# A decoder layer with 32 experts: an fp32 gather, conditioning folded into router and gather, a last expert in pieces, and five extra TensorE products between router and experts

## The chip, the cores and the metric

The kernel runs on one core of one Trainium2 chip. The metric is the device time of one execution in microseconds. Three executions of the kernel before took 1200.47, 1199.97 and 1198.20 us (median 1199.97). The rows come from a further, profiled execution.

## What is computed

One layer on 256 tokens of width 1024, all in fp32. `LN` is layer normalisation without gain and bias, `ada` is a row of 6 x 1024 numbers from the condition `c`.

```
ada = silu(c) @ W_ada + b_ada -> shift1, scale1, gate1, shift2, scale2, gate2
u    = LN(x) * (1 + scale1) + shift1
proj = u @ w_in -> pool channels | q | k | v | two branch gates
mix  = (sigmoid(g_P) * pool branch + sigmoid(g_A) * attention branch) @ w_o
x    = LN(alpha * x + (1 + gate1) * mix) * ln1_g + ln1_b
u2   = LN(x) * (1 + scale2) + shift2
logits = u2 @ w_router + b_router          # 32 experts
top 4 of 32, softmax over the four -> weight of each (token, expert)
expert e: g = min(u2 @ wg + bg, 7), up = clip(u2 @ wu + bu, -7, 7)
          h = g * sigmoid(1.702 g) * (up + 1);   y = h @ wd + bd
ffn  = sum over the four chosen experts of weight * y
x    = LN(alpha * x + (1 + gate2) * ffn) * ln2_g + ln2_b
```

## The kernel before

Tokens stand in two tiles of 128 (`NT` = 2), features in eight tiles of 128 (`KT` = 8). Each engine has a program written out by hand; semaphores tie them. The order of the work is the order of these programs.

**Weights and SyncE.** SyncE issues nearly all weight loads. `ring` holds eight slots of 2 MB. The front part (`FRONT`) streams `w_ada`, `w_in`, `w_attn_out`, `w_pool_out` and `w_o` through six of them. An expert is six units of 2 MB: gate 0 and 1, up 0 and 1, down 0 and 1. As slots come free the first eight units are loaded, and two extra units (units 8 and 9, which are the up units of the second expert, read from `extra_tiles`) go into tiles that the norm, the rows and `x_tok` leave: L424 when `u2` is written, L426 when `gate2_halves` is, L428 when the bf16 parts of `u2` are, L430 when `x_tok` has been seeded into PSUM. After that each load waits until TensorE has used the unit that held its slot (`pe_unit_used`): L440 in the first turn, L445 in the loop of seven more turns of four experts.

**The front on TensorE.** Jobs of projection products (L1091, L1083), attention (L1115 to L1133), the two branches (L1163), the output projection (L1177). The rows of gate1, shift2, scale2 and gate2 come from VectorE sums over `w_ada` (L724), which `row` (L1070) sums over the partitions and spreads to all 128 in a product with ones; ScalarE copies each from PSUM (L499).

**From the output projection to the experts.** VectorE adds the residual and norms twice (L829, L831, L834; `scaled_norm`, L700 to L711), for tile 0 and then tile 1; the second call writes `u2`. TensorE transposes `u2` (L1186), ScalarE copies it to `u_t` (L578), TensorE forms the logits (L1198) and adds the router's bias (L1200), then seeds the four PSUM banks of the output with alpha * x (L1209). VectorE picks the top four (L843 to L856). Meanwhile ScalarE and GpSimd (and VectorE for one step, L861) split `u2` into three bf16 parts whose sum is `u2` (L587, L1023). VectorE makes the mask of the chosen (L863); three small products rank the tokens of each expert (L1215 to L1218); four transpose the weights (L1222). `pick_expert` (L872) compares ranks and gives, for one expert, a 256 x 64 matrix of zeros and ones.

**An expert on TensorE** (`turn`): two gate units on the 64 gathered tokens (`stream`, L1245, whose two products per weight tile go to the two halves of the array), bias (L1252), transposes of the scatter matrix (L1237), two up units, bias, the gather for the next expert (L1230: 8 feature tiles x 2 token tiles x 3 parts), transposes of `h` (L1265), the combine of the expert before (L1271), two down units. VectorE forms `gate_min` (L907), the picks and the scatter matrix of the next expert (L872 to L888), `h` (L917 to L921) and `y` (L924); ScalarE the sigmoid and the copies from PSUM (L637 to L645).

**The end.** After the last expert its combine stops the four banks. VectorE takes the sums of each tile from PSUM (L972, L973), norms it (L977 to L984), and SyncE writes it out.

## Time and profile before

| what | us |
|---|---|
| three executions, median (lowest to highest) | 1199.97 (1198.20 to 1200.47) |
| the profiled execution | 1200.63 |
| its span, first to last instruction | 1198.80 |
| TensorE busy in the span | 1091.6 (91%) |
| VectorE, ScalarE, GpSimd busy | 308.1, 156.9, 23.0 |
| bytes read, mean rate | 460.33 MB, 385 GB/s over the span |
| mean granted TensorE clock (1 is full) | 0.988 |

The span is counted from the first instruction. Busy times are of one engine and overlap. TensorE has two queues of records in the profile: `PE` for the moving of columns, `PEld` for the loading of weights ahead of it. An fp32 product stands there as two records. `<-` names what ended the idle time before a row.

### The profile page before, as it was taken

Reading aid. Unit: us, or ns where it says so; the run is one execution under the profiler, and the core shown is the slowest. Engines: PE = TensorE matmul, PEld = TensorE weight load, DVE = VectorE, ACT = ScalarE, POOL = GpSimd, SP = SyncE. Lnnn points to the kernel's source line nnn. Section 1 sums busy time; section 2 is a strip of 40 time slices with the busy share of each in tenths; the row PEclk is TensorE's granted clock in tenths of the full one; section 3 lists DMA queues with packets and bytes.
Section 4 is the critical chain, followed back from the end, with each engine's and each line's share of the span. In section 5 each row is a group of like instructions: output and inputs, shape, how many; then the busy total and the mean of one; then the engine's idle time right before and its main releaser. Section 6 shows DMA issues by size and latency. Waiting matters only on the chain.

```text
span 1198.8 us, 14756 instructions
## 1 busy us (share of the span) xinstructions
PE 1091.6 (91%) x6295; PEld 497.1 (41%) x6295; DVE 308.1 (26%) x571; ACT 156.9 (13%) x260; POOL 23.0 (2%) x30
## 2 busy tenths in 40 slices
PE   4999999979999999999999889999998899999985
PEld 1768888544333343333333333333333333333332
DVE  4296563481112111111111111111111111111113
ACT  1202332041001011100110011001100110010001
POOL 0000400020000000000000000000000000000000
PEclk9999999988999999999999999999999999999998
DMA  9999549467999999999999999999999999999993
GB/s 369 346 331 346 216 157 369 180 242 325 379 429 427 428 428 428 427 429 429 429 429 429 429 428 429 429 429 429 429 429 429 429 429 429 429 429 428 429 429 154
DMA packets 55110, 461.79 MB, mean 385 GB/s; under 512 B 6558, under 2 KB 8350, under 8 KB 29354
## 3 DMA queue, kind: packets, MB, share of 16 engines
q1 hardware_dynamic: 50816, 458.24, 91.9%
q10 hardware_dynamic: 4266, 3.15, 0.9%
q8 instruction: 21, 0.34, 0.1%
q14 instruction: 7, 0.06, 0.0%
HBM read 460.33 MB, written 1.05 MB: 385 GB/s over the span
## 4 chain that ended last, share of the span: by engine, by line
DMA 48%; PE 48%; DVE 2%; ACT 1%; SPq 0%; issue 0%; DVEq 0%
PE bank L1245 24%; DMA ring<-w_up 24%; DMA ring<-w_gate 22%; PE bank L1091 9%; PE bank L1271 3%; PE bank L1230 3%; PE bank L1177 2%; DMA ring<-w_in 2%; PE bank L1163 2%; PE bank L1083 2%; PE bank L1265 1%; PE bank L1115 1%; PE bank L1131 1%; PE bank L1070 0%; PE bank L1252 0%
## 5 line engine op out<-in xcount | busy, mean ns | idle before, releaser
L1245 PE MATMUL bank<-ring,feat_region 128*64 128x512 f32 x3040 | 678.8, 597 | 68.1 <-DMA ring<-w_up 44.3
L1245 PEld LDWEIGHTS bank<-ring,feat_region 128*64 128x64 f32 x3040 | 208.9, 137 | 512.8 <-issue 389.4
L1091 PE MATMUL bank<-feat_region,ring 128*128 128x256 f32 x512 | 114.4, 384 | 2.8 <-DMA ring<-w_in 2.8
L1091 PEld LDWEIGHTS bank<-feat_region,ring 128*128 128x128 f32 x512 | 98.0, 192 | 19.7 <-issue 3.4
L924 DVE TENSOR_TENSOR gate_region<-bank,row_region 128x512 f32<-128x512 f32 x32 | 22.1, 692 | 313.2 <-PE bank L1245 313.2
L907 DVE TENSOR_SCALAR gate_region<-bank 128x512 f32<-128x512 f32 x32 | 22.1, 692 | 237.8 <-PE bank L1252 237.8
L637 ACT ACTIVATE ln_tok<-bank 128x256 f32<-128x256 f32 x32 | 12.3, 385 | 516.9 <-PE bank L1237 516.9
L919 DVE TENSOR_SCALAR acc_region<-bank 128x512 f32<-128x512 f32 x32 | 22.1, 692 | 209.7 <-PE bank L1252 209.7
L1271 PE MATMUL bank<-gate_region,ln_tok 64*128 64x512 f32 x264 | 65.6, 615 | 0.8 <-DVE gate_region L924 0.8
L1230 PEld LDWEIGHTS bank<-row_region,gate_region 128*128 128x128 bf16 x1584 | 56.3, 118 | 20.5 <-issue 20.1
L1230 PE MATMUL bank<-row_region,gate_region 128*128 128x64 bf16 x1584 | 59.9, 199 | 0.0
L642 ACT ACTIVATE feat_region<-bank 128x512 f32<-128x512 f32 x32 | 19.1, 597 | 295.4 <-PE bank L1230 295.4
L724 DVE SCALAR_TENSOR_TENSOR acc_region<-ring,small,acc_region 128x512 f32<-128x512 f32 x64 | 49.6, 776 | 2.3
L1271 PEld LDWEIGHTS bank<-gate_region,ln_tok 64*128 64x128 f32 x264 | 22.7, 186 | 21.1 <-issue 15.5
L1177 PE MATMUL bank<-ring,gate_region 128*128 128x512 f32 x64 | 27.6, 592 | 0.0
L1252 PE MATMUL bank<-bias_parts,attn_region 96*64 96x512 bf16 x128 | 24.8, 381 | 0.0
L1265 PE MATMUL bank<-const,feat_region 128*128 128x128 f32 x128 | 24.0, 310 | 0.0
L917 DVE TENSOR_TENSOR acc_region<-acc_region,gate_region 128x512 f32<-128x512 f32 x32 | 22.0, 687 | 6.7 <-ACT acc_region L640 6.7
L921 DVE SCALAR_TENSOR_TENSOR feat_region<-acc_region 128x512 f32<-128x512 f32 x32 | 22.2, 692 | 1.1
L1083 PE MATMUL bank<-ring,feat_region 128*128 128x512 f32 (+1 forms) x64 | 21.0, 486 | 0.0
L640 ACT ACTIVATE acc_region<-gate_region 128x512 f32<-128x512 f32 x32 | 20.2, 630 | 0.1
L645 ACT ACTIVATE feat_region<-bank 128x512 f32<-128x512 f32 x32 | 19.1, 598 | 0.7
(186 smaller groups left out, 496.5 us busy)
## 6 DMA issues: line engine op xcount, KB each, us to landing
ring<-w_gate SPq DMA_DIRECT2D x64, 2048.0 KB, 32.1
ring<-w_down SPq DMA_DIRECT2D x64, 2048.0 KB, 35.4
ring<-w_up SPq DMA_DIRECT2D x62, 2048.0 KB, 35.2
ring<-w_in SPq DMA_DIRECT2D x9, 2048.0 KB, 13.0
ring<-w_ada SPq DMA_DIRECT2D x8, 2048.0 KB, 14.1
ring<-w_ada SPq DMA_DIRECT2D x8, 1024.0 KB, 15.7
ring<-w_o SPq DMA_DIRECT2D x2, 2048.0 KB, 9.8
ring<-w_pool_out SPq DMA_DIRECT2D x1, 2048.0 KB, 9.8
```

What stands on the lines that cost most here:

```text
L724: ins = nc.vector.scalar_tensor_tensor(out=acc, in0=w[:, k, :], scalar=c_silu[:, k:k + 1], in1=acc, op0=ALU.mult, op1=ALU.add)
L907: nc.vector.tensor_scalar(gate_min, G_BANK[:, :], SWIGLU_LIMIT, None, ALU.min) \
L921: nc.vector.scalar_tensor_tensor(out=h, in0=up_c, scalar=1.0, in1=sig, op0=ALU.add, op1=ALU.mult).then_inc(h_ready, 1)
L1083: last = nc.tensor.matmul(dst[:, cols], u_t[:, k, t * P:(t + 1) * P], w[:, k, :], start=k == 0, stop=k == KT - 1)
L1091: last = nc.tensor.matmul(dst[:, q * S:(q + 1) * S], w[:, k, f * P:(f + 1) * P], u_t[:, k, :], start=k == 0, stop=k == KT - 1)
L1163: last = nc.tensor.matmul(bank[b + n % 2][:, q * S:(q + 1) * S], w[:, k, f * P:(f + 1) * P], src[:, k, :], start=k == 0, stop=k == kk - 1)
L1177: last = nc.tensor.matmul(bank[2 + 2 * t + hf][:, :], gates[:, k, t * P:(t + 1) * P], unit_view(u)[:, k % 4, hf * HALF:(hf + 1) * HALF], s ...
L1230: last = nc.tensor.matmul(M_BANK[:, k * CAP:(k + 1) * CAP], u2_parts[:, m, t, feature_cols(k)], pick_tok[:, b, t, :], start=(t, m) == (0, ...
L1245: last = nc.tensor.matmul(dst[hf * CAP:(hf + 1) * CAP, :], lhs(k0 + k), tiles[k][:, hf * HALF:(hf + 1) * HALF], start=first and k == 0, st ...
L1252: last = nc.tensor.matmul(dst[hf * CAP:(hf + 1) * CAP, :], pick_bias[:, b, :], bias_parts[:, which, hf * HALF:(hf + 1) * HALF], start=Fals ...
L1265: last = nc.tensor.transpose(G_BANK[:, k * P:(k + 1) * P], h[:, feature_cols(k)], ident)
L1271: last = nc.tensor.matmul(bank[2 * t + hf][:, :], scatter_t[rows, b, t, :], values[rows, :], start=False, stop=stop)
```

## The change

Names and lines in this section are those of the changed kernel.

- **Gather in fp32.** `u2` is no longer split. `gather` (L1330) is 8 x 2 fp32 products per expert from `u2` and an fp32 `pick_tok`, in place of 48 in bf16. GpSimd's and ScalarE's splitting steps are gone.
- **Shift and scale of u2 are folded.** `plain_norm` (L749) writes the bare norm, its columns reordered by fours. The rows of shift2 and scale2 go to 32 partitions each of one bank (`row_group`, L1162), ScalarE copies the bank, four transposes make columns, and VectorE scales `router_w` and forms `shift_sum` before the output projection. The gathered tokens are scaled and shifted on their way from PSUM: by ScalarE in eight small tiles for the first expert (`select_tile`, L631, each released by itself), by two VectorE operations for the others.
- **Top-k.** One comparison over 128x128 for each tile, and the softmax, products and sum for both tiles together.
- **Gate2** comes from two products with 64 columns of weights, straight into the two halves that the experts use.
- **`keep_busy`** (L1283): a product of the identity with the first 454 columns of the constant table, into bank 3. Two stand behind the logits of tile 0, one ahead of the third seed, two behind the logits of tile 1.
- **The last expert** is written out: its six units come in 2, 2, 2, 4, 2 and 4 transfers (`PIECES`), each waited for by itself (`last_stream`, L1454); it has no gather; the combine of the expert before it is put between its up units; `h` is made and transposed in two halves.
- **The end.** ScalarE takes the sums of tile 1 (a copy and a square with running sums over both banks) while VectorE norms tile 0.
- The first gather stands ahead of the transposes of the weights. The path for an expert with over 64 tokens is moved behind the combine; it isn't entered with these inputs.

```diff
+PIECES = (2, 2, 2, 4, 2, 4)
...
+        scatter_t = view(gate_region, 0, 512).rearrange("p (b t n) -> p b t n", b=2, t=NT)
+        spare_tile = view(gate_region, D, D)
+        pick_tok = view(row_region, 256, 256).rearrange("p (b t r) -> p b t r", b=2, t=NT)
...
-            sp.wait_ge(part_ready, 3 * NT)
-            sp.dma_start(ln_tok[:, D:2 * D], source(SLOTS + 1)[:, 3, :]).then_inc(extra_landed[1], 16)
+            sp.wait_ge(mix_done, 2 * NT)
+            sp.dma_start(spare_tile, source(SLOTS + 1)[:, 3, :]).then_inc(extra_landed[1], 16)
...
+            for k in range(UNITS):
+                n = (BODY - 1) * UNITS + k
+                sp.wait_ge(pe_unit_used, (TURNS - 1) * (BODY * UNITS) + (n - SLOTS + 1))
+                for q in range(PIECES[k]):
+                    rows = slice(q * (4 // PIECES[k]), (q + 1) * (4 // PIECES[k]))
+                    sp.dma_start(expert_view(n - EXTRA)[:, rows, :], expert_source(NE - 1, k)[:, rows, :]) \
+                      .then_inc(piece_landed[k][q], 16)
...
+            def plain_norm(t, n_std):
+                step(nc.vector.bn_aggr(moments[:, t, :], stats[:, t]), moments_ready)
+                dve.wait_ge(std_ready, n_std)
+                step(nc.vector.reciprocal(rstd[:, t:t + 1], std[:, t:t + 1]))
+                for hf in range(2):
+                    cols = slice(hf * HALF, (hf + 1) * HALF)
+                    step(nc.vector.tensor_scalar(u2[:, t, cols].rearrange("p (q a) -> p q a", q=4),
+                                                 x_tok[:, t, cols].rearrange("p (a q) -> p q a", q=4),
+                                                 moments[:, t, 0:1], rstd[:, t:t + 1], ALU.subtract, ALU.mult),
+                         u2_ready)
...
+            def keep_busy(n):
+                for _ in range(n):
+                    nc.tensor.matmul(bank[3][:, 0:N_CONST], ident, const[:, 0:N_CONST], start=True, stop=True)
...
-                nc.tensor.matmul(bank[4 + t][:, 0:NE], one[0:1, :].to_broadcast([1, P]), b_router_sb,
+                nc.tensor.matmul(bank[4 + t][:, 0:NE], one.to_broadcast([P, P]), shift_sum,
                                  start=False, stop=True).then_inc(logits_done, 1)
 
+                keep_busy(2)
                 for n in ((0, 1, 2), (3,))[t]:
                     if n == 0:
                         pe.wait_ge(scaled_ready, 1)
                     if n == 2:
+                        keep_busy(1)
                         pe.wait_ge(moments_ready, 2 + 2 * NT)
...
                 for k in range(KT):
                     for t in range(NT):
-                        for m in range(3):
-                            last = nc.tensor.matmul(M_BANK[:, k * CAP:(k + 1) * CAP],
-                                                    u2_parts[:, m, t, feature_cols(k)], pick_tok[:, b, t, :],
-                                                    start=(t, m) == (0, 0), stop=(t, m) == (NT - 1, 2))
+                        last = nc.tensor.matmul(M_BANK[:, k * CAP:(k + 1) * CAP], u2[:, t, k * P:(k + 1) * P],
+                                                pick_tok[:, b, t, :], start=t == 0, stop=t == NT - 1)
```

The order of TensorE's instructions between the output projection and the first expert, before (names are destination <- operands, then the output's shape):

```order
L1198 MATMUL bank4<-router_w,feat_region 128x32 x8
L1200 MATMUL bank4<-router_w,const 128x32
L1209 MATMUL bank0<-x_tok,acc_region 128x512
L1209 MATMUL bank1<-x_tok,acc_region 128x512
L1209 MATMUL bank2<-x_tok,acc_region 128x512
L1186 MATMUL bank6<-const,ln_tok 128x128 x4
L1186 MATMUL bank7<-const,ln_tok 128x128 x4
L1198 MATMUL bank5<-router_w,feat_region 128x32 x8
L1200 MATMUL bank5<-router_w,const 128x32
L1209 MATMUL bank3<-x_tok,acc_region 128x512
```

And the same stretch in the changed kernel:

```order
L1308 MATMUL bank4<-router_w,const 128x32
L1285 MATMUL bank2_3<-const 128x454 x2
L1319 MATMUL bank0<-x_tok,acc_region 128x512
L1319 MATMUL bank1<-x_tok,acc_region 128x512
L1285 MATMUL bank2_3<-const 128x454
L1319 MATMUL bank2_3<-x_tok,acc_region 128x512
L1291 MATMUL bank6<-const,ln_tok 128x128 x4
L1291 MATMUL bank7<-const,ln_tok 128x128 x4
L1306 MATMUL bank5<-router_w,feat_region 128x32 x8
L1308 MATMUL bank5<-router_w,const 128x32
L1285 MATMUL bank2_3<-const 128x454 x2
L1319 MATMUL bank2_3<-x_tok,acc_region 128x512
```

The transposes of tile 1 keep their place behind the third seed; five products with the constant table are put in, three of them ahead of these transposes.

TensorE behind the ranking products, before (`bank7` takes the gathered tokens, `bank5` the transposed weights):

```order
L1218 MATMUL bank6<-attn_region 128x32
L1222 MATMUL bank5<-const,attn_region 32x128 x4
L1230 MATMUL bank7<-row_region,gate_region 128x64 x48
L1245 MATMUL bank4<-ring,feat_region 64x512 x16
L1252 MATMUL bank4<-bias_parts,attn_region 64x512 x2
```

And now:

```order
L1328 MATMUL bank6<-attn_region 128x32
L1333 MATMUL bank7<-row_region,ln_tok 128x64 x16
L1383 MATMUL bank5<-const,attn_region 32x128 x4
L1347 MATMUL bank4<-ring,feat_region 64x512 x16
L1354 MATMUL bank4<-bias_parts,attn_region 64x512 x2
```

The gather has 16 products for 48 and stands ahead of the four that transpose the weights.

## Rows read from the trace of the kernel before

**Rows 1.** The page: rate of the transfers in 40 equal slices of the span.
```profile
GB/s 369 346 331 346 216 157 369 180 242 325 379 429 427 428 428 428 427 429 429 429 429 429 429 428 429 429 429 429 429 429 429 429 429 429 429 429 428 429 429 154
```

**Rows 2.** Windows: us, PE, PEld, DVE, ACT, POOL busy, PEclk, DMA share, GB/s.
```profile
273.00:280.00 7.00, 7.00 (x28) 2.10 (x26) 0.00 (x0) 0.61 (x1) 0.56 (x2) 0.76 0.22 40
...
320.00:325.00 5.00, 5.00 (x26) 1.58 (x23) 0.00 (x0) 0.00 (x0) 0.00 (x0) 1.00 0.64 201
...
500.00:800.00 300.00, 271.00 (x1650) 100.93 (x1651) 44.45 (x90) 27.83 (x46) 0.00 (x0) 1.00 1.01 428
...
1178.00:1180.00 2.00, 2.00 (x12) 0.66 (x10) 0.00 (x0) 0.34 (x1) 0.00 (x0) 1.00 0.02 8
```

**Rows 3.** The chain of waits, 345 to 372 us: start us, us, what.
```profile
345.40 13.88 PE bank L1245 x64
...
367.11 1.72 PE bank L1230 x48
...
371.36 13.88 PE bank L1245 x64
```

**Rows 4.** Timeline, TensorE and VectorE, 1140 to 1197 us: start us, us, engine, line.
```profile
1140.05 3.65 PE L1245 MATMUL bank<-ring,feat_region 128*64 128x512 f32 x16 [1.25 <-DMA ring<-w_up]
...
1169.41 3.65 PE L1245 MATMUL bank<-ring,feat_region 128*64 128x512 f32 x16 [1.24 <-DMA ring<-w_up]
...
1177.46 7.09 PE L1245 MATMUL bank<-ring,feat_region 128*64 128x512 f32 x32
...
1185.35 1.99 PE L1271 MATMUL bank<-gate_region,ln_tok 64*128 64x512 f32 x8 [0.80 <-DVE gate_region L924]
...
1194.86 1.42 DVE L984 SCALAR_TENSOR_TENSOR x_tok<-x_tok,small,pool_region 128x512 f32<-128x512 f32 x2
```

**Rows 5.** Timeline of SyncE's queue, 267 to 324 us.
```profile
267.55 0.43 SPq L430 DMA_DIRECT2D x_tok<-w_up  x1
...
278.03 3.76 SPq L440 DMA_DIRECT2D ring<-w_down  x2
...
323.07 3.76 SPq L440 DMA_DIRECT2D ring<-w_gate  x2
```

**Rows 6.** Timeline of VectorE, 246 to 268 us.
```profile
246.11 0.69 DVE L829 TENSOR_TENSOR ln_tok<-bank,row_region 128x512 f32<-128x512 f32 x1 [1.28 <-PE bank L1177]
...
251.57 1.93 DVE L707 SCALAR_TENSOR_TENSOR x_tok<-x_tok,small,pool_region 128x512 f32<-128x512 f32 x1
...
256.02 1.54 DVE L707 SCALAR_TENSOR_TENSOR ln_tok<-ln_tok,small,row_region 128x512 f32<-128x512 f32 x2
...
262.69 0.19 DVE L843 MAX8 attn_region<-bank 128x8 f32<-128x32 f32 x1
...
267.48 0.20 DVE L863 TENSOR_SCALAR attn_region<-attn_region 128x64 bf16<-128x64 f32 x1
```

**Rows 7.** Timeline of VectorE at 203 us and of GpSimd at 251 us.
```profile
203.11 0.69 DVE L818 TENSOR_TENSOR gate_region<-gate_region,bank 128x512 f32<-128x512 f32 x1 [8.33 <-PE bank L1163]
...
250.83 2.12 POOL L1023 TENSOR_TENSOR ln_tok<-ln_tok,gate_region 128x1024 f32<-128x1024 f32 x1 [29.43 <-ACT gate_region L587]
```

**Rows 8.** Groups of VectorE instructions by line.
```profile
L722 DVE TENSOR_SCALAR acc_region<-row_region,const 128x512 f32<-128x512 f32 x8 | 3.9, 487 | 21.1 <-PE bank L1070 20.9
```

**Rows 9.** Timeline of TensorE: its weight loads, and the first expert's products.
```profile
113.76 0.85 PEld L1115 LDWEIGHTS bank<-ring 64*128 64x128 f32 x7 [0.76 <-issue]
...
202.62 3.43 PEld L1163 LDWEIGHTS bank<-pool_region,ring 128*128 128x128 f32 x16
...
249.43 1.86 PEld L1198 LDWEIGHTS bank<-router_w,feat_region 128*128 128x128 f32 x16 [1.66 <-issue]
...
272.37 9.05 PE L1245 MATMUL bank<-ring,feat_region 128*64 128x512 f32 x32 [0.69 <-ACT feat_region L632]
```

**Rows 10.** Windows of 1 us; the granted clock is the column after POOL.
```profile
262.00:263.00 1.00, 0.82 (x2) 0.00 (x0) 0.97 (x3) 0.20 (x1) 0.00 (x0) 0.86 1.12 475
...
276.00:277.00 1.00, 1.00 (x8) 0.25 (x6) 0.00 (x0) 0.00 (x0) 0.00 (x0) 0.82 0.00 0
```

More of the change, by code:

```diff
@@ L898, in _, with expert_steps @@
             base = counts[moe_chain.name]
-            own = 3
-            with dve.Fori(0, TURNS) as i:
-                for j in range(BODY):
+            own = 4
+            def expert_steps(i, experts):
+                for j in range(experts):
                     def chain(ins, k):
@@ L1102, in _ @@
             job(10)
-            row(6)
+            row_group(6)
             pe.wait_ge(rotated, QT)
@@ L1219, in _ @@
               .then_inc(rank_done, 1)
-            for t in range(NT):
-                for hf in range(2):
-                    last = nc.tensor.matmul(U_BANK[hf * CAP:hf * CAP + NE, t * P:(t + 1) * P],
-                                            weight[:, t, 0:NE], ident, start=True, stop=True)
-            last.then_inc(weight_t_done, 1)
             def gather(b):
@@ L1277, in _, with turn @@
             pe.wait_ge(picked, 1)
-            pe.wait_ge(part_ready, 3 * NT)
             gather(0).then_inc(gather_done, 1)
-            def turn(i, first):
-                for j in range(BODY):
+            for t in range(NT):
+                for hf in range(2):
+                    last = nc.tensor.matmul(U_BANK[hf * CAP:hf * CAP + NE, t * P:(t + 1) * P],
+                                            weight[:, t, 0:NE], ident, start=True, stop=True)
+            last.then_inc(weight_t_done, 1)
+            def turn(i, first, experts=BODY):
+                for j in range(experts):
                     n0 = UNITS * j
```

374 lines of the change are left out of this document (249 added, 125 removed).

## The prediction

> **What bounds the kernel now.** I read the slices first [rows 1]: transfers run at 428 to 429 GB/s in nearly every slice from 330 us on, and have holes only before that and in the last slice. So the expert loop lives from its weights. The stretches confirm it [rows 2]: at 500 to 800 us TensorE is busy 271.0 of 300 us, the queue is never below full rate. The chain of waits gives the pace that TensorE could keep: an expert takes 371.36 - 345.40 = 25.96 us while the loads are still ahead, of which the gather of the tokens (L1230) has 1.72 us [rows 3]. Late in the run the same line is released by the landing of w_up at 1140.05 and again at 1169.41: 29.36 us per expert, the pace of 12.58 MB at 429 GB/s [rows 4]. TensorE's spare 3.4 us per expert buys nothing; what counts is (a) when the queue starts to run without pause, (b) how long it pauses after that, (c) what follows the last byte.
>
> For (a): ten units of 2 MB (eight ring slots, two extra tiles) are loaded before the experts begin, then the queue stands still until the first slot is used: the next load is issued at 278.03 [rows 5], and almost nothing moves from 273 to 280 us [rows 2]. For (b): once the eight freed slots are filled, 320 to 325 us has 201 GB/s, because the two extra units of the second expert free no slot and the next load is issued only at 323.07 [rows 2, 5]. From 324.9 on (1.8 us after issue) the queue is busy to its last byte at about 1178.5 [rows 2]: 853.6 us that nothing in the change shortens. For (c): 1198.8 - 1178.5 = 20.3 us. TensorE is late there, not the queue: after the last w_up landing it does U, gather, transposes, combine, and only at 1177.46 starts the two down units; the last combine follows at 1185.35, the last two VectorE operations end at 1194.86 + 1.42 [rows 4].
>
> **The router stretch, part by part.** The output projection ends at 246.1 [rows 6].
> - Added ahead of it on TensorE: four transposes for the shift and scale columns, paced 0.11 us like L1186's eight (0.80 us of loads for seven), behind the last gate job, where TensorE and then ScalarE (pool rows) are on the path: **+0.45**. The six new VectorE operations on the router's weights (about 1.8 us) lie in its 8.33 us of idle time before L818 [rows 7]. The partial row products keep 512 columns, so they cost what they did.
> - VectorE, second token tile. L707 took 1.93 instead of 0.75 us, beside GpSimd's 128x1024 subtraction at 250.83 [rows 6, 7]; that subtraction is gone: -1.2. The second norm (L701 1.28, a reciprocal, two L707 that end at 256.02 + 1.54: 3.06 in all [rows 6]) becomes ScalarE's root 0.29, a reciprocal 0.16 and two 512-wide TENSOR_SCALARs. A contiguous one in SBUF took 0.487 [rows 8], each of those two L707, with two inputs, 0.77; these read every fourth element, so I take 0.69: about 2.1 instead of 3.06, -0.95 (ends -1.35 and -0.8).
> - The Trainium skill, "VectorE: DVE Perf Modes", section "Mode 2×_2P", says that a one-input operation in SBUF is split over two ports along its outer dimension, with no demand on the stride: by that the two operations cost 0.49 each and the sum would be 0.4 us lower. No row of before has such a stride.
> - From u2 complete to logits complete: 257.56 to 261.77 before (0.92 ahead of the MAX8 at 262.69). After: four transposes 0.45 and a semaphore, ScalarE's copies, of which the last stands behind the exponent of tile 0 (0.28 + 0.19), 0.58, then eight products at 0.11 per record and the shift row: 3.0 us. -1.2.
> - Top-k of tile 1 then starts at once. Before, MAX8 stood at 262.69 behind L861 (1.22 us, also gone): -0.9. MAX8 to the bf16 mask took 262.69 to 267.48 = 4.8 us, with an L849 that took 1.65 instead of 0.23 us beside GpSimd, ScalarE late behind a copy, and four small L852 [rows 6]. After: 0.2 + 0.2 + 0.3 + 0.2 + 0.3 + 0.3 + 0.2 + 0.2 + 0.4 + 0.55 (sum over 128x256, from 0.37 for 128x128) = 2.7. -2.1.
> - These make **-6.35**. Mask to gather: pick_expert now stands ahead of pick_biases, **-0.1**.
> - The five products with the constant table move 454 columns in two records each; 0.216 us for a record of 256 [rows 9] makes 0.77 us a product at full clock. Three of them stand between the logits of tile 0 and the third seed. TensorE ends the gate rows at 248.1, logits at 250.3, two of them at 251.8, two seeds at 253.5, one more at 254.3, the seed at 255.1; u2 of tile 1 is ready at 255.1 to 255.8. The cover is thus used up to the last 0.1 us. The other two and the last seed end at 261.0, the mask comes at 261.5. I cost all five at **0**; bare of that cover they are 3.8 us.
> - Gather: 48 bf16 products become 16 fp32 products, 32 records, 128 rows x 128 columns of weights, 64 columns moved. Fp32 records with weights of 128 columns are paced (0.85 - 0.19)/6 = 0.11 us with 128 columns moved, (1.86 - 0.19)/15 = 0.11 with 32, and (3.43 - 0.19)/15 = 0.216 with 256 [rows 9]. So the weight load sets 0.112, and 64 lies between 32 and 128: 3.6 us. The first gather took 2.75 at half clock: **+0.85**. Its release of the first products (eight small ScalarE tiles, each released alone) takes 0.6 instead of 0.7: **-0.1**.
> - The clock. TensorE's granted clock fell to 0.50 (1.2 GHz) at about 262.7, after the thin logits and an idle 5 us, and came back to 2.4 GHz at 276.4, in the first expert's products [rows 10]: those took 9.05 us [rows 9] where 7.09 are usual [rows 4]. With the five products and no long gap I expect 2.4 GHz there: **-1.95**.
>
> SyncE's last extra loads are issued some 6 us earlier too, right behind the first ones, since nothing but the projection and the seeds is waited for; the second expert reads them only after 307, so this moves nothing. So the first slot is freed 0.45 - 6.35 - 0.1 + 0.85 - 0.1 - 1.95 = **-7.2 us** earlier, at 270.8.
>
> **The loop.** 25.96 - 1.72 + 3.6 = 27.8 us per expert, still under 29.36: TensorE would reach the end of the last expert some 18 us before the queue if never held, so it is held. VectorE's two new 0.69 us operations on the gathered tokens fall in the 6.9 us of the down products. But the wait of (b) lies behind two gathers: the load of 323.07 comes 2 x 1.86 later against the first: **+3.7**.
>
> **The tail.** The last expert's units come in 2 or 4 pieces, it has no gather (1.72), the combine of the expert before it moves between the U pieces, and the hidden transposes are halved. TensorE then waits for pieces: last byte, one piece of products 0.87 and 0.2 latency, L924 0.75, combine starts 1.9 us after the last byte; before 1185.35 - 1178.5 = 6.85: -4.95. From there tile 0 keeps its 6.1 us, tile 1 has its sums from ScalarE (ready at about 5.7) and needs 3.2 of VectorE instead of 4.8: -1.6. **-6.55**, ends -3 (pieces late) and -7.
>
> **Sum.** -7.2 + 3.7 - 6.55 = -10.05: span 1188.75. The profiled execution took 1200.63 for a span of 1198.8, and lies 0.66 above the median 1199.97; so 1190.6 beside the profiled one, **1189.9** beside the median.
>
> **Rivals.**
> 1. The clock falls anyway (the change does not do what its products are for). The gather moves few columns and stands behind gaps of 0.7 and 0.9 us. Then half the gather and the first products run at 1.2 GHz: 1.6 + 1.95 = +3.5, **1193.4**. For: the same stretch lost it before. Against: 2.4 us of dense columns ahead of it. Chance 0.25.
> 2. The five products lie on the path, because u2 is ready sooner than I count: +3.8, **1193.7**. Chance 0.05.
> 3. Small transfers run slower. The last extra loads, 0.5 MB and right behind it, at 267.55, 1 MB [rows 5], moved in 4.5 us, 350 GB/s, alone in the queue; a last expert at that rate takes 35.9 instead of 29.4: +6.5, **1196.4**. Against: eight slots of loads are queued ahead. Chance 0.04. The Trainium skill, "DMA: Bandwidth & Descriptors", section "Bandwidth", asks for transfers of at least 1 MiB for 75% of the peak, which most of the pieces break; by it the last expert would cost some 9.8 us more.
> 4. Slower: TensorE becomes the bound in the gather. If its records are paced like the 256-column ones, 0.216 us, a gather takes 6.9 us and an expert 31.1, over 29.36; 31 of these from the first products at 267, the last expert and the end give about **1272**. It decides from a gather of 4.3 us, 0.134 us a record, on. Against: the two rows at 0.11. Chance 0.04.
>
> **Numbers.** Forecast 0.59, of 1187.5 to 1192.5 (stride price, tail). With rivals 1 and 2 taken in, and the better end of the tail and of the strides, the range is 1186.0 to 1195.5. A measurement of this kernel can tell some 0.2% (2.4 us) from no change. Forecast and rivals 1 to 3 are all faster by more than that; the gains of tail and start failing together have 0.03, for no difference; rival 4 has 0.04, slower; that leaves 0.93 for faster.
>
> **What would show it.** Right: granted clock 1.0 from 250 to 280; mask at about 261.5, gather 3.6 us, first slot freed at 270.8; a hole of some 8 us in the transfers around 317 to 325; last byte near 1175, TensorE waiting for each piece, end 13.8 us later. Wrong: a gather above 4.3 us or no waits for landings late in the run (rival 4); clock 0.5 at 265 (rival 1); u2 ready before TensorE is free (rival 2); under 420 GB/s in the last 30 us (rival 3).

## The result, and the profile after

| what | before | after |
|---|---|---|
| executions, median (lowest to highest), us | 1200.38 (1198.20 to 1200.80), 6 | 1195.59 (1194.33 to 1197.88), 6 |
| the profiled execution, its span | 1200.63, 1198.80 | 1195.32, 1193.50 |
| TensorE busy in the span | 91% | 96% |
| mean granted TensorE clock | 0.988 | 0.996 |

The six executions before are the three that were known and three more. The changed kernel takes 0.9963 of the time before, 95% interval 0.9950 to 0.9976: faster by 4.8 us of medians. The forecast was 1189.9 with 1186.0 to 1195.5 as range; the result lies just outside, with less than half of the gain. One execution of the kernel without the five products (e1, below) took 3053.75 us and is in none of the numbers here.

The page of the changed kernel: rate of the transfers in 40 slices, and the shares of the chain that ended last.

```profile
GB/s 369 356 326 344 220 146 382 181 276 357 343 429 427 427 427 428 428 427 429 429 427 427 429 429 428 427 429 430 429 426 429 429 429 428 427 429 429 428 417 197
...
PE 71%; DMA 26%; DVE 2%; ACT 0%; SPq 0%; issue 0%; DVEq 0%; ACTq 0%
```

The last slice holds more than in [rows 1]. The chain goes through TensorE for 71% of the span; before it was 48%, with 48% transfers.

VectorE ahead of the experts, then TensorE's first gather and first gate products (start us, us, engine, line):

```profile
246.66 0.69 DVE L888 TENSOR_TENSOR ln_tok<-bank,row_region 128x512 f32<-128x512 f32 x1 [2.21 <-PE bank L1278]
...
250.61 0.75 DVE L744 SCALAR_TENSOR_TENSOR x_tok<-x_tok,small,pool_region 128x512 f32<-128x512 f32 x1
...
254.47 1.53 DVE L755 TENSOR_SCALAR ln_tok<-x_tok,small 128x512 f32<-128x512 f32 x2
...
258.99 0.20 DVE L903 MAX8 attn_region<-bank 128x8 f32<-128x32 f32 x1 [1.73 <-PE bank L1308]
...
261.74 0.20 DVE L918 TENSOR_SCALAR attn_region<-attn_region 128x64 bf16<-128x64 f32 x1
```
```profile
262.95 3.79 PE L1333 MATMUL bank<-row_region,ln_tok 128*128 128x64 f32 x32 [0.72 <-DVE row_region L927]
...
267.32 7.09 PE L1347 MATMUL bank<-ring,feat_region 128*64 128x512 f32 x32
```

Against [rows 6] and [rows 9]: the output projection ends 0.55 us later, 250.61 took 0.75 us without GpSimd beside it, the mask comes at 261.74 (267.48 before), the gather takes 3.79 us, and the first gate products take 7.09 us, so at 2.4 GHz.

SyncE's queue, the first freed slot and the load that ends the pause:

```profile
271.00 3.76 SPq L455 DMA_DIRECT2D ring<-w_down  x2
...
319.85 3.76 SPq L455 DMA_DIRECT2D ring<-w_gate  x2
```

Windows of the changed kernel (us; PE, PEld, DVE, ACT, POOL busy; granted clock, DMA share, GB/s):

```profile
265.00:270.00 5.00, 4.97 (x38) 3.13 (x39) 0.00 (x0) 3.20 (x11) 0.00 (x0) 1.00 0.79 323
...
315.00:320.00 5.00, 5.00 (x24) 1.54 (x22) 0.25 (x1) 0.00 (x0) 0.00 (x0) 1.00 0.26 100
...
1150.00:1165.00 15.00, 15.00 (x74) 4.99 (x72) 2.08 (x3) 0.99 (x2) 0.00 (x0) 1.00 1.02 417
...
1174.00:1175.00 1.00, 1.00 (x8) 0.35 (x6) 0.00 (x0) 0.12 (x2) 0.00 (x0) 1.00 0.61 250
...
1176.00:1177.00 1.00, 1.00 (x6) 0.29 (x4) 0.00 (x0) 0.46 (x2) 0.00 (x0) 1.00 0.19 78
...
1177.50:1177.60 0.10, 0.10 (x4) 0.09 (x2) 0.00 (x0) 0.00 (x0) 0.00 (x0) 1.00 0.10 41
```

The end of the transfers in the kernel before:

```profile
1176.00:1177.00 1.00, 1.00 (x8) 0.39 (x4) 0.00 (x0) 0.25 (x1) 0.00 (x0) 1.00 0.62 262
1177.00:1178.00 1.00, 1.00 (x8) 0.25 (x6) 0.00 (x0) 0.95 (x1) 0.00 (x0) 1.00 0.38 156
...
1178.05:1178.10 0.05, 0.05 (x4) 0.04 (x2) 0.00 (x0) 0.05 (x1) 0.00 (x0) 1.00 0.76 328
```

First slot at 271.00 against 278.03 [rows 5]: 7.0 us sooner. From there to 319.85 are 48.85 us, 45.04 before: 3.8 us lost. A packet counts in the window in which it starts. The last one of the weights has 4 KB, starts between 1177.5 and 1177.6, keeps one of the 16 DMA engines busy for 0.16 us and so ends at 1177.7. Before, the last one has 16 KB, starts at 1178.05 to 1178.10, takes 0.6 us and ends at 1178.7, a little behind the 1178.5 that the prediction read from [rows 2]. From the load that ends the pause to the end of the last packet are 857.8 us, 855.6 before: 2.2 us lost.

TensorE's last two experts, to be held against [rows 4]:

```profile
1138.37 3.65 PE L1347 MATMUL bank<-ring,feat_region 128*64 128x512 f32 x16 [1.26 <-DMA ring<-w_up]
1142.17 3.79 PE L1333 MATMUL bank<-row_region,ln_tok 128*128 128x64 f32 x32
...
1148.32 7.09 PE L1347 MATMUL bank<-ring,feat_region 128*64 128x512 f32 x32
1155.23 7.04 PE L1462 MATMUL bank<-ring,feat_region 128*64 128x512 f32 x32
...
1162.79 3.65 PE L1462 MATMUL bank<-ring,feat_region 128*64 128x512 f32 x16
...
1167.65 3.65 PE L1462 MATMUL bank<-ring,feat_region 128*64 128x512 f32 x16
...
1173.60 7.09 PE L1462 MATMUL bank<-ring,feat_region 128*64 128x512 f32 x32
1181.48 1.99 PE L1373 MATMUL bank<-gate_region 64*128 64x512 f32 x8 [0.79 <-DVE gate_region L1007]
```

The landing at 1138.37 is the last that TensorE waits for. For all pieces of the last expert it comes too late to wait: 43.1 us of its own work, with only VectorE's 0.79 and short steps between, lead to the last combine at 1181.48, which is 3.8 us behind the last byte. From there to the end are 12.0 us (1198.8 - 1185.35 = 13.45 before). So 15.8 us follow the last byte, 20.1 before: 4.3 saved. The sum, -7.0 + 3.8 + 2.2 - 4.3, is the -5.3 of the spans.

### The profile page after: what moved, and what is told of

Same layout as the page of the kernel before. It is cut to its first block, busy times and chain, and to the rows that moved or that the text cites. A ratio compares the mean times of both kernels' runs of the same rounds, so it can differ in the third digit from the quotient of the medians.

```text
span 1193.5 us, 13616 instructions
## 1 busy us (share of the span) xinstructions
PE 1141.9 (96%) x5749; PEld 558.1 (47%) x5749; DVE 341.6 (29%) x623; ACT 130.9 (11%) x228; POOL 17.0 (1%) x27
## 3 DMA queue, kind: packets, MB, share of 16 engines
q10 hardware_dynamic: 3498, 3.15, 0.9%
## 4 chain that ended last, share of the span: by engine, by line
PE 71%; DMA 26%; DVE 2%; ACT 0%; SPq 0%; issue 0%; DVEq 0%; ACTq 0%
PE bank L1347 38%; DMA ring<-w_up 23%; PE bank L1188 10%; PE bank L1333 7%; PE bank L1373 4%; PE bank L1278 2%; DMA ring<-w_in 2%; PE bank L1462 2%; PE bank L1264 2%; PE bank L1180 2%; PE bank L1367 1%; PE bank L1354 1%; PE bank L1212 1%; PE bank L1228 1%; PE bank L1339 0%; PE bank L1167 0%
## 5 line engine op out<-in xcount | busy, mean ns | idle before, releaser
L1347 PE MATMUL bank<-ring,feat_region 128*64 128x512 f32 x2944 | 649.1, 595 | 20.0 <-DMA ring<-w_up 19.3
L1347 PEld LDWEIGHTS bank<-ring,feat_region 128*64 128x64 f32 x2944 | 205.0, 137 | 439.0 <-issue 397.0
L1333 PEld LDWEIGHTS bank<-row_region,ln_tok 128*128 128x128 f32 x1024 | 116.7, 192 | 20.3 <-issue 19.4
L1333 PE MATMUL bank<-row_region,ln_tok 128*128 128x64 f32 x1024 | 121.1, 276 | 0.7 <-DVE row_region L927 0.7
L1373 PE MATMUL bank<-gate_region 64*128 64x512 f32 x264 | 65.8, 616 | 0.8 <-DVE gate_region L1007 0.8
L648 ACT ACTIVATE gate_region<-bank 128x256 f32<-128x256 f32 x31 | 11.9, 385 | 470.6 <-PE bank L1339 470.6
L653 ACT ACTIVATE feat_region<-bank 128x512 f32<-128x512 f32 x31 | 18.6, 599 | 338.9 <-PE bank L1367 338.9
L979 DVE TENSOR_TENSOR feat_region<-bank,small 128x512 f32<-128x512 f32 x31 | 21.4, 692 | 69.0 <-PE bank L1333 69.0
L1373 PEld LDWEIGHTS bank<-gate_region 64*128 64x128 f32 x264 | 22.6, 186 | 21.9 <-issue 16.5
L981 DVE TENSOR_TENSOR feat_region<-feat_region,small 128x512 f32<-128x512 f32 x31 | 21.4, 692 | 1.1
L1462 PE MATMUL bank<-ring,feat_region 128*64 128x512 f32 x96 | 21.4, 595 | 0.0
```

What stands on the lines that cost most here:

```text
L1333: last = nc.tensor.matmul(M_BANK[:, k * CAP:(k + 1) * CAP], u2[:, t, k * P:(k + 1) * P], pick_tok[:, b, t, :], start=t == 0, stop=t == NT - 1)
L1347: last = nc.tensor.matmul(dst[hf * CAP:(hf + 1) * CAP, :], lhs(k0 + k), tiles[k][:, hf * HALF:(hf + 1) * HALF], start=first and k == 0, st ...
L1373: last = nc.tensor.matmul(bank[2 * t + hf][:, :], scatter_t[rows, b, t, :], values[rows, :], start=False, stop=stop)
L1462: last = nc.tensor.matmul(dst[hf * CAP:(hf + 1) * CAP, :], lhs(4 * (k % 2) + kt), tiles[kt][:, hf * HALF:(hf + 1) * HALF], start=first and ...
```

## The experiments

Theories. **A**: the five products hold the clock, and are worth 3.5 us or more. **B**: the end hangs on TensorE's own work from its last wait on (the expectations of e5 and e6 give the name B to a second statement: the pause of the queue hangs on TensorE's work ahead of it). **C**, against B: it hangs on the last bytes, late because small transfers are slower. Medians of two kernels on different chips don't compare; ratios are to the kernel before on the same chip. A time inside a kernel comes from one profiled execution. "First slot" is the time at which SyncE's queue issues the first load into a freed ring slot. In two of the kernels, e2 and e5, a part of the work is left out, as their expectations say.

### The products alone, taken away (e1)

```diff
-                keep_busy(2)
...
-                        keep_busy(1)
```

> The changed kernel without its five products with the constant table; nothing else moves. Theory A (they hold the clock): without them the granted clock falls to 0.5 somewhere between 252 and 270 us, the first gather or the first expert's products run at 1.2 GHz, the first slot is freed at 273 to 275 us instead of 271.0, and the span is 2 to 4 us longer than 1193.5. Rival (the clock would have stayed up anyway, the gaps being shorter than before): first slot at 271.0, span within 0.5 us. Rival (they lie on the path): first slot up to 1 us earlier, span shorter.

Median 1200.84, ratio 1.0011 (1.0000 to 1.0021), span 1199.2. Windows of 1 us of this run:

```profile
264.00:265.00 1.00, 0.90 (x5) 0.90 (x6) 0.97 (x5) 0.00 (x0) 0.00 (x0) 0.64 0.93 393
265.00:266.00 1.00, 1.00 (x7) 1.00 (x6) 0.27 (x2) 0.00 (x0) 0.00 (x0) 0.50 0.93 393
...
274.00:275.00 1.00, 1.00 (x6) 0.15 (x4) 0.00 (x0) 0.98 (x2) 0.66 (x1) 0.74 0.06 16
```

The clock falls at 264.3 (0.64 of that window's microsecond), in the first gather, to 1.2 GHz, and comes back at 274.5. The first slot is freed at 276.92. 1.15 us of the lateness stand ahead of the gather already (it starts at 264.10 and not 262.95); this profile has a granted clock of 0.66 from 30 to 40 us, where the changed kernel's has 0.83. So the fall in the gather costs 4.8 us, more than the 3.5 that the prediction gave it. **Without the products no gain is left that can be measured.** By the traces, the pause and the transfers take back a large part of what the router stretch and the tail gain, and in this run the clock takes the rest. No run takes another single part out of the router stretch; that its changes bring VectorE's mask 5.7 us sooner is read from the trace.

### Which of them, and how many

Four kernels with other numbers of products:

```diff
# e11: the three of tile 0 alone
-                keep_busy(2)
+                if t == 0:
+                    keep_busy(2)
# e14: the two behind tile 1 alone (t == 1, and keep_busy(1) left out)
# e10: a sixth, behind the last seed; e15: and a seventh, behind the ranking
+            keep_busy(1, M_BANK)
             pe.wait_ge(weight_ready, 1)
...
               .then_inc(rank_done, 1)
+            keep_busy(1, M_BANK)
```

> The changed kernel without the two products behind the logits of tile 1; the three of tile 0 stay. TensorE then has some 1.5 us less of wide products behind the thin logits and a longer idle stretch ahead of the mask. Theory A'' (the last two decide, since nothing else stands between the thin logits of tile 1 and the thin gather): as without any product, median 1200 to 1201, mean clock 0.988 to 0.992. Rival (the three of tile 0 decide): as the changed kernel, median near 1195.6.

> The changed kernel with only the two products behind the logits of tile 1. Theory A'': most of the gain is kept, median 1195.6 to 1197.5. Rival (the three of tile 0 decide, or all five are needed): median above 1199.

> The changed kernel, with a sixth product of the same kind behind the last seed, into the bank of the gathered tokens, where TensorE waits for the mask (it stood idle from 261.36 to 262.28 and most of the time to 262.95). Some executions of the changed kernel and of its variants show a mean granted clock of 0.993 instead of 0.995 to 0.997, and the profile of the variant with whole units had 1.2 GHz from 265.7 to 272.2 in spite of the five products. Theory A' (the five hold the clock only in part of the executions, and less idle time ahead of the gather holds it in more): all executions at 0.995 or more, the median at 1194.8 to 1195.3, the highest below 1196.5. Rival (what decides is the thin fp32 gather itself, or chance from execution to execution): the same spread as the changed kernel, median 1195.6, some executions above 1197.

> The changed kernel with the sixth product of the run before and a seventh behind the three ranking products, so that TensorE is busy up to the first gather (it then starts some 0.15 us later). With the sixth alone 3 of 12 executions still had a mean clock of 0.993. Theory D (the idle stretches ahead of the gather start the fall): all executions at 0.995 or more, median 1195.0 to 1195.5. Rival (the gather's own thin products start it, by chance): still a quarter or more of the executions at 0.993, median within 0.7 us of the changed kernel's.

| products | median (lowest to highest) | ratio, 95% | executions with mean clock 0.993 or less |
|---|---|---|---|
| none | 1200.84 (1198.87 to 1202.26) | 1.0011 (1.0000 to 1.0021) | 9 of 9 |
| three, tile 0 | 1199.48 (1197.29 to 1201.04) | 0.9994 (0.9983 to 1.0004) | 12 of 12 |
| two, tile 1 | 1196.15 (1193.64 to 1198.15) | 0.9965 (0.9950 to 0.9981) | 2 of 7 |
| five | 1195.59 (1194.33 to 1197.88) | 0.9963 (0.9950 to 0.9976) | 1 of 6 |
| six | 1196.37 (1193.30 to 1198.46) | 0.9974 (0.9962 to 0.9986) | 3 of 12 |
| seven | 1194.66 (1193.81 to 1194.93) | 0.9954 (0.9940 to 0.9969) | 0 of 6 |

The kernel without products ran on another chip than those with two, three, six and seven, so the ratios are what to compare. The two products behind the logits of tile 1 do nearly all of it (0.9965 against 0.9963 with all five). The three of tile 0 by themselves leave the ratio at 0.9994, which can't be told from before; against no products that is 2 us by the ratios, but the profiles don't show where: the clock is lost in the gather all the same, and the first slot comes at 276.69. These three cost nothing either: without them the ranking products start at 261.98, with them at 261.99. TensorE with three, and with seven products:

```profile
262.83 7.09 PE L1334 MATMUL bank<-row_region,ln_tok 128*128 128x64 f32 x32 [0.72 <-DVE row_region L927]
```
```profile
261.06 0.93 PE L1285 MATMUL bank<-const 128*128 128x454 f32 x2
...
261.97 1.01 PE L1285 MATMUL bank<-const 128*128 128x454 f32 x2
262.84 3.79 PE L1335 MATMUL bank<-row_region,ln_tok 128*128 128x64 f32 x32
```

With three the gather takes 7.09 us, with seven TensorE has no idle time from 260 to 265 us, and the gather its 3.79. The sixth alone, which still leaves 0.72 us idle right ahead of the gather, changed nothing that can be seen; the seventh fills just that gap. Its median is below the 1195.0 that was expected at the least, but its interval contains the ratio of the five.

### The changed kernel once more (e18)

> The changed kernel itself once more, for its spread beside the run above. From the variants that leave the five products and the gather ahead of the experts as they are (8 of 19 timed executions of the whole units and the gather in the tail at a mean clock of 0.994 or less): a median near 1195.6, a third of the executions at 0.993 or 0.994 and above 1197, the rest at 0.995 to 0.997 between 1194 and 1196.5. If the seven products make no difference, its spread is that of the seven products' run (1.1 us).

Median 1196.19 (1194.51 to 1200.53), ratio 0.9975 (0.9962 to 0.9987); 3 of 12 executions at 0.993 or less. With the first six of the changed kernel and the five variants (e2, e3, e4, e5 and e16 below) that leave this stretch as it is, 14 of 57 executions with five products lie there, against 0 of 13 with seven (six in e15, seven in e17). This is a count of suspects, not of proven cases, for the mean over the span also holds other falls. The profiled execution of this very run lost the clock in the gather and has a mean of 0.994, since it kept 2.4 GHz from 30 to 40 us; the one of e2 kept the clock in the gather and has 0.994 too, with 0.66 there. With 0.994 counted in, it is 23 of 57 against 2 of 13. So the count speaks for the seven, but does not show that they hold the clock more often. The profiled execution of e18, at the gather, and again late in the loop:

```profile
261.26 4.96 PE L1333 MATMUL bank<-row_region,ln_tok 128*128 128x64 f32 x32 [0.72 <-DVE row_region L927]
```
```profile
1134.61 3.65 PE L1347 MATMUL bank<-ring,feat_region 128*64 128x512 f32 x16 [0.65 <-DMA ring<-w_up]
1140.21 5.35 PE L1347 MATMUL bank<-ring,feat_region 128*64 128x512 f32 x16 [1.94 <-DMA ring<-w_up]
```

The second row waits 1.94 us for w_up, and its products take 5.35 us instead of 3.65. The Trainium skill, "TensorE: Matmul & The Clock Gate", section "HAM oscillation — how this bites in real kernels", says that waits for transfers between products make the clock swing between its levels; this row agrees, while the waits of 1.26 us that other experts have in the same place are followed by no fall.

### The products in the kernel before (e9)

> The kernel before plus only the five products, at the same places behind its two logits. Before, the clock fell at 262.7 us and came back at 276.4; the first expert's gate products took 9.05 us instead of 7.09 and the gather 2.75 instead of 1.72. Theory A (the products alone hold the clock, in any body): the clock stays at 2.4 GHz through the first expert, the first slot is freed about 3.3 us sooner, 278.03 - 3.3 = 274.7, and the median comes down by 3 to 4 us to about 1196. Rival (the products hold it only where the wait between them and the gather is short; here VectorE's mask still comes at 267.5, some 5 us behind TensorE's last product): the clock falls to 0.50 as before, the median stays within 1 us of before.

Beside the products, TensorE's wait for the rows (`row_ready`) is moved ahead of the first two here; it holds nothing up in the profile. Median 1198.74, ratio 0.9989 (0.9977 to 1.0001), first slot at 277.27 (278.03 before). The theory that the products alone hold the clock is out. The rival has the outcome, though 1.3 us by the ratio and not under 1, but not the place: the clock falls already while the products run, not in a wait behind them.

```profile
252.00:253.00 1.00, 1.00 (x3) 0.58 (x2) 1.00 (x1) 0.63 (x1) 0.53 (x1) 0.50 0.89 377
...
263.00:264.00 1.00, 1.00 (x3) 0.52 (x2) 0.34 (x2) 1.00 (x4) 0.47 (x1) 0.50 1.01 430
```

The clock is at 1.2 GHz from 251.8 and again from 262.0, both times while the products with the table run (from 251.35 and 261.53) behind the thin ones of a tile's logits; it comes back at 265.3, TensorE stands idle for 1.45 us ahead of the ranking products, and at 268.8, in the gather, it falls once more. What the products do depends on the body around them: they bring little without the other parts (0.9989), and the other parts bring nothing without them (1.0011), so the 0.9963 belongs to both together.

### The pause (e5, e6)

```diff
-                    gather(1 - b).then_inc(gather_done, 1)
+                    gather(1 - b, 1 if first and j < 2 else NT).then_inc(gather_done, 1)
```

> The changed kernel, with the gathers that the first two experts' turns make for the second and third expert taking only the first of the two token tiles (8 products of 16, 2.00 us instead of 3.79; half of these experts' tokens are left out). Theory B (the pause of the queue lies behind these two gathers and all of what follows moves with it): from the first slot freed to the load that ends the pause 48.85 - 3.6 = 45.3 us, as in the kernel before (45.04), and the span shorter by the same 3.6 us, about 1190 at a clock that holds. Rival (TensorE's chain at the end is bound by something else than the queue's start): the pause is shorter but the end moves by less than 1 us.

Median 1193.25, ratio 0.9949 (0.9931 to 0.9967).

```profile
272.07 3.76 SPq L455 DMA_DIRECT2D ring<-w_down  x2
...
317.36 3.76 SPq L455 DMA_DIRECT2D ring<-w_gate  x2
```

45.29 us, as expected, and a span of 1190.9; the first slot is 1.07 us later than in the changed kernel, for a granted clock of 0.83 instead of 0.91 from 20 to 40 us. Less that, the end moves by the whole 3.6 us: what the two gathers add ahead of the load that ends the pause, the end pays. The ratios give 1.7 us, with intervals that overlap; three of the six executions have a mean clock of 0.993.

> The changed kernel, with the gather that the second expert's turn makes for the third put behind its two down units, so that it no longer stands ahead of the load that ends the pause. Nothing is left out. Theory B: that load is issued 3.8 us sooner against the first slot, 48.85 - 3.8 = 45.05 us behind it; the third expert then waits for its gathered tokens, some 2 to 3 us of TensorE time, which its spare 1.5 us per expert gives back long before the end; span about 1193.5 - 3.8 = 1189.7. Rival (that exposed wait frees the third expert's slots later and makes a new hole in the transfers): the hole takes the gain, span 1192 to 1194.

Median 1201.18, ratio 1.0013 (0.9999 to 1.0027): worse than the rival even. The profiled execution (span 1200.1) also lost the clock in the first gather, which puts the first slot at 273.91; these 2.9 us aren't the edit's.

```profile
314.64 0.73 PE L1367 MATMUL bank<-const,feat_region 128*128 128x128 f32 x4 [1.67 <-DVE feat_region L976]
315.30 3.15 PE L1373 MATMUL bank<-gate_region 64*128 64x512 f32 x8
318.38 7.57 PE L1347 MATMUL bank<-ring,feat_region 128*64 128x512 f32 x32
```
```profile
322.56 3.76 SPq L455 DMA_DIRECT2D ring<-w_gate  x2
334.87 3.76 SPq L455 DMA_DIRECT2D ring<-w_up  x2
```

The gather had covered the making of `h`. Without it TensorE waits 1.67 us, loses the clock from 316 to 319.4 us (the combine takes 3.15 instead of 1.99 us), and frees the slot 48.65 us behind the first, and behind the exposed gather the next load comes 5.4 us later than its usual distance of 6.9.

### The tail (e2, e3, e4, e16, e17)

> The changed kernel; the gather for the last expert takes one token tile of two (8 products for 16), so the last expert works on part of its tokens. Theory B (the end hangs on TensorE's own chain from the landing of the second up unit of the expert before the last, 1138.37 us, in which this gather has 3.7 us): the down products of the last expert end 1.85 us earlier (1178.7 for 1180.5), span 1191.6. Rival C (the end hangs on the last bytes, late because small transfers are slower): no change, the last byte stays at 1177.7 and the span within 0.4 us of 1193.5.

Median 1195.35, ratio 0.9966 (0.9954 to 0.9977), span 1193.3, first slot 1.17 us later, again with a clock of 0.66 from 30 to 40 us. The ratio shows no gain over the changed kernel; what follows is read from the profiles. 54.1 us instead of 55.1 follow the last wait of the expert before.

```profile
1143.04 2.00 PE L1333 MATMUL bank<-row_region,ln_tok 128*128 128x64 f32 x16
...
1164.29 1.94 PE L1462 MATMUL bank<-ring,feat_region 128*64 128x512 f32 x8 [0.48 <-DMA ring<-w_up]
```

The gather is 1.79 shorter; 1.1 reach the end, for now a piece of w_up is waited for, 0.48 us. So B holds in this profile, but the landings stand close behind it: 1.1 us off TensorE's work is all that helps.

```diff
-PIECES = (2, 2, 2, 4, 2, 4)
+PIECES = (1, 1, 1, 1, 1, 1)
```

> The changed kernel with the six units of the last expert in one transfer each. Theory B: the last byte comes some 1 to 2 us earlier (at 429 instead of 400 to 420 GB/s in the last 30 us), TensorE's chain hardly moves, span within 0.6 us of 1193.5. Rival C (the pieces cost the time): span 1 to 2 us shorter. Rival (the pieces earn their keep at the end): span over 1 us longer.

Median 1197.13, ratio 0.9975 (0.9961 to 0.9989), span 1196.9, first slot at 274.26, since the clock fell in this execution's gather. Less these 3.26 us the span is the changed kernel's to 0.15: no worth of the pieces is to be seen. The last packet, 16 KB again, starts between 1179.6 and 1179.7 and ends at 1180.2. From the load that ends the pause, at 323.10, to there are 857.1 us, 0.7 less than with pieces and 1.5 more than before, so of the 2.2 us lost in the transfers the pieces made about 0.7.

```profile
263.05 4.92 PE L1333 MATMUL bank<-row_region,ln_tok 128*128 128x64 f32 x32 [0.72 <-DVE row_region L927]
```
```profile
1150.00:1165.00 15.00, 15.00 (x72) 4.96 (x70) 1.11 (x2) 0.12 (x1) 0.00 (x0) 1.00 1.01 429
...
1179.60:1179.70 0.10, 0.10 (x4) 0.10 (x2) 0.00 (x0) 0.10 (x1) 0.00 (x0) 1.00 0.39 164
```

```diff
# all experts: gather between the two up units, combine ahead of the transposes of h
+                        if k == 0:
+                            gather(1 - b).then_inc(gather_done, 1)
...
-                    gather(1 - b).then_inc(gather_done, 1)
```

> The changed kernel with each expert's gather put between its two up units, and the combine ahead of the transposes of h (which it covers instead of the gather). Same work. Theory B: the gather fills the wait for the second up unit, the chain behind the landing at 1138 us is 3.7 us shorter, then the last byte (1177.7) decides: down products end at 1178.5 to 1179, span 1191.3 to 1192. Rival C: no change. The pause of the transfers at 317 to 321 us stays in both.

Median 1205.15, ratio 1.0046 (1.0028 to 1.0064): slower by 10 us than the changed kernel.

```profile
1096.87 1.99 PE L1373 MATMUL bank<-gate_region 64*128 64x512 f32 x8
1100.22 13.95 PE L1347 MATMUL bank<-ring,feat_region 128*64 128x512 f32 x64 [0.69 <-ACT feat_region L653]
```

`h` is late now, the wait of 0.69 us for its copy no longer hides, and makes 0.69 of the 1.08 us that an expert takes longer: 28.93 us (the next such row stands at 1129.15), not 27.85. TensorE catches up only 0.4 us per expert on the transfers' 29.36 instead of 1.5, and hasn't caught up at the end: no landing is waited for in the last experts.

```diff
# the expert before the last alone: gather between the up units, combine ahead of the transposes
-PIECES = (2, 2, 2, 4, 2, 4)
+PIECES = (1, 1, 1, 4, 1, 4)        # e16
+PIECES = (2, 2, 4, 4, 2, 4)        # e17, with the seven products
```

> The changed kernel with the turn of the expert before the last changed: its gather for the last expert stands between its two up units (where TensorE waited 1.26 us for w_up), and the combine stands ahead of the transposes of h, where h is waited for; PIECES is (1, 1, 1, 4, 1, 4). Theory B with C (after the landing at 1138.37 TensorE's own work is just as late as the transfers): down units of that expert some 3 us sooner; TensorE then waits for each unit of the last expert; the last combine starts about 2 us behind the last byte, 2.1 us sooner than the 1181.48 of the changed kernel, and 0.5 to 0.9 us more is saved by larger transfers: span 1190.5 to 1191.5 if the clock holds. Rival (a new wait in the expert before the last, or whole units that land late, take it back): span 1193 or more.

> Seven products, the gather for the last expert between the up units of the expert before, and PIECES (2, 2, 4, 4, 2, 4): the first up unit of the last expert in four transfers. Theory B (TensorE's work from the landing of that unit on sets the end): from its last quarter's landing to the last combine some 16.1 us instead of the 18.7 from a whole unit's; the last combine at 1179.7 to 1180.2 against 1181.48, span 1191.7 to 1192.3 from a first slot at 270.9, median 1193.1 to 1193.6 with a spread under 1.5 us. Theory C (the last bytes set it): more small pieces make the transfers slower, the last byte comes later than 1177.4, span 1193 or more.

The first: median 1195.52, ratio 0.9968 (0.9954 to 0.9982). Its profiled execution lost the clock in the gather (first slot at 274.07); less these 3.07 us its last combine stands at 1181.41, where the changed kernel has it: no gain.

```profile
1165.79 3.65 PE L1472 MATMUL bank<-ring,feat_region 128*64 128x512 f32 x16 [0.51 <-DMA ring<-w_up]
...
1184.48 1.99 PE L1373 MATMUL bank<-gate_region 64*128 64x512 f32 x8 [0.80 <-DVE gate_region L1007]
```

It waits for the whole w_up and then has 18.7 us of its own work, while the transfers need 14.5 more. That is the expectation's rival. The second: median 1194.77 (1192.60 to 1195.81), ratio 0.9965 (0.9952 to 0.9978).

```profile
1133.12 3.65 PE L1349 MATMUL bank<-ring,feat_region 128*64 128x512 f32 x16 [0.65 <-DMA ring<-w_up]
...
1147.58 7.09 PE L1349 MATMUL bank<-ring,feat_region 128*64 128x512 f32 x32 [0.69 <-ACT feat_region L653]
...
1180.74 1.99 PE L1375 MATMUL bank<-gate_region 64*128 64x512 f32 x8 [0.79 <-DVE gate_region L1007]
```

No piece is waited for now. The last wait for a landing has moved to 1133.12, and 47.6 us of TensorE's work follow, of which 0.69 is the wait for `h` as in the kernel just above. The combine comes 0.74 us sooner than in the changed kernel, not 1.5, and only 0.25 sooner than in the seven products' own run (1180.99); both spans are 1193.1. So the rearranged tail gained nothing in the span, the median and the spread (3.2 us) are above what was expected, and no landing holds the end: B, not C.

Best of the kernels that do all the work is the one with seven products, 0.9954 of before against 0.9963 and 0.9975 for the changed kernel. The intervals overlap. Its spread is narrow (1.1 us of six executions), but the other kernel with seven products spreads over 3.2, and the changed kernel's first six over 3.6, so no difference is shown.

## Why the prediction missed

**Router stretch: right.** First slot freed 7.0 us sooner (7.2 predicted), mask at 261.74 (261.5), gather 3.79 (3.6), first gate products at 2.4 GHz. The two strided operations of the norm took 1.53, so 0.77 each, the dear end of the bound. By the rule of the Trainium skill cited there ("VectorE: DVE Perf Modes", section "Mode 2×_2P") they would have taken 0.49 each; the measurement decides against that for this stride with two column scalars; no run parts the two.

**The clock: right in the profiled execution, as a chance in the others.** Rival 1 had 0.25; 14 to 23 of 57 executions are suspect of it, by where one counts. Its price, 3.5, stands between the 3.3 and 3.1 of two profiles (first slot 274.26 and 274.07) and the 4.8 without products. The products lie under cover, as forecast: the ranking products wait another 0.64 us for VectorE behind the last seed.

**The loop: right.** 27.85 us per expert (gate products at 399.72 and 427.57), the pause 3.8 us longer (3.7 predicted), and the half gathers show that the end pays for it. Rival 4 is out.

**"853.6 us that nothing in the change shortens": the first failing step.** It became 2.2 us longer. The last expert moves at 417 GB/s (1150 to 1165 us), not 429, and the rate then fades from 1174 to 1177.7, for 3.7 us; before, it faded from 1176 to 1178.7, for 2.7. About 0.7 us goes with the pieces (e3). The rest stays with whole units, whose fade runs from 1176 to 1180.2, and why is open. The sign of rival 3 (under 420 GB/s) appeared, but what the pieces cost is a ninth of its 6.5 us. The Trainium skill ("DMA: Bandwidth & Descriptors", section "Bandwidth") asks for 1 MiB and more to reach 75% of the peak. The prediction says that most of the pieces break this; they are eight of sixteen, the other eight have just 1 MiB. Behind a full queue all of them together ran at 97% of the rate of whole units, so the 9.8 us worked out there did not come.

**"TensorE then waits for pieces": the second.** -6.55 became -4.3. The work from the combine on was right (12.0 against 11.85). But the combine starts 3.8 us behind the last byte, not 1.9, for TensorE is not in wait there; no piece of the last expert is waited for. I took its spare 1.5 us per expert as a sign that it is always held; held it is at the up units, and behind them come 43.1 us of its own work for the rest of two experts, with a gather that is 2.07 us longer than before. The transfers need 39.3 from there. A pace that is faster on average doesn't say that the last part of the work is.

**The median.** The profiled execution lay 0.25 above the six of before and 0.27 under the six of after, where I had taken 0.66 off: 0.9 of the 5.7 us between forecast and result.

## What to carry to other kernels

Where an engine is held by transfers, sum its own work from its last wait to the end and hold it against what the transfers still need and what follows them; the longer of the two counts, and shortening one by 1.8 us gave 1.1. Filling of idle time is worth trying right up to the next products: here two products behind the last logits did nearly what five did and three ahead of them little. That a kernel without any gap keeps the clock more often is not shown: 13 executions are too few, and two of them have 0.994. A step that covers another's latency (the gather covers `h`) has a price when it is moved.

## What was not expected of the hardware

- The same program keeps or loses 2.4 GHz in the same stretch from execution to execution. In the first profile of the changed kernel the gather takes 3.79 us, in the second (e18) 4.96. With whole units, the same program up to there, it starts at 263.05 and the clock falls at 265.5; in the changed kernel's first profile it starts at 262.95 and no fall comes. What decides wasn't found.
- There is a second such place, ahead of all that was changed. TensorE stands idle from 31 to 33 us, and of the ten microseconds from 30 to 40 the profiles have a granted clock of 1.00 (e18), 0.83 (before, the changed kernel and most others) or 0.66 (e1, e2, e5). The first gather then starts at 261.26 in e18, at 262.95 in the changed kernel's first profile and at 264.11 in e2, where the programs are the same up to there: 2.85 us between executions, nearly as much as the fall in the gather costs.
- An idle stretch of 1.67 us behind thin work was followed by a fall in the middle of the loop (e6), one of 1.94 us by another (second run of the changed kernel); the waits of 1.26 us that each expert has were not, in any profile here.
- In a profile's mean over the span a single fall is hardly to be seen (0.993 or 0.994 for 0.996), and costs 3 us. The mean even holds the 0.50 of the last microseconds of the changed kernel, from 1187.6 on, where TensorE has nothing left to do and the fall costs nothing.
